# Making the per-layer gate's products of p at the beginning of the kernel and keeping them in DRAM

**Trace summary.** How to read it: one execution, slowest core, us unless ns; L and a number is a source line. 1 busy time by engine, 2 the same in 40 slices (tenths; PEclk the granted TensorE clock), 3 DMA queues, 4 the chain that set the end, 5 groups by cost and what they waited for, 6 DMA issues and landing times. The chain is left out here.

```text
span 3669.7 us, 45868 instructions
## 1 busy us (share of the span) xinstructions
PE 3450.8 (94%) x18249; PEld 2856.6 (78%) x18249; DVE 2273.2 (62%) x2946; ACT 1577.4 (43%) x1963; POOL 861.0 (23%) x398
## 2 busy tenths in 40 slices
PE   6999999999999999999999889999787899999996
PEld 4666777677778778878887767777676899999996
DVE  3334446636347676656764654545766899999996
ACT  3244443334321343331114433343545677777674
POOL 3111111111212345544422211111222122112210
PEclk9999999999999999999999999999998899999998
DMA  3111113132465223345531123132642999999996
GB/s 131 41 46 58 58 61 113 64 136 103 151 212 171 89 86 112 107 174 194 194 128 58 43 93 130 67 115 85 188 153 95 383 376 380 383 378 380 377 383 239
DMA packets 128135, 617.98 MB, mean 168 GB/s; under 512 B 14450, under 2 KB 14842, under 8 KB 103091
## 3 DMA queue, kind: packets, MB, share of 16 engines
q1 hardware_dynamic: 123170, 597.73, 44.0%
q0 software_dynamic: 4608, 16.78, 1.7%
q10 hardware_dynamic: 144, 0.52, 0.1%
HBM read 515.95 MB, written 99.00 MB: 168 GB/s over the span
## 5 line engine op out<-in xcount | busy, mean ns | idle before, releaser
L264 PE MATMUL bank<-XH,WH 128*128 128x512 f32 (+1 forms) x2312 | 928.3, 401 | 49.8 <-ACT stg L2323 8.6
L266 PE MATMUL bank<-XH,WL 128*128 128x512 f32 (+1 forms) x2312 | 901.4, 390 | 0.0
L265 PE MATMUL bank<-XL,WH 128*128 128x512 f32 (+1 forms) x2312 | 899.9, 389 | 0.0
L252 POOL TENSOR_TENSOR WL<-WR,WH 128x1024 fp32r<-128x1024 f32 (+1 forms) x179 | 411.4, 2299 | 1802.6 <-ACT WH L244 1802.6
L264 PEld LDWEIGHTS bank<-XH,WH 128*128 128x128 f32 x2312 | 438.2, 190 | 181.5 <-issue 46.0
L265 PEld LDWEIGHTS bank<-XL,WH 128*128 128x128 f32 x2312 | 439.2, 190 | 95.0 <-issue 6.8
L266 PEld LDWEIGHTS bank<-XH,WL 128*128 128x128 f32 x2312 | 438.3, 190 | 90.8
L244 ACT ACTIVATE WH<-WR 128x1024 fp32r<-128x1024 f32 (+1 forms) x179 | 175.4, 980 | 547.0 <-PE bank L266 532.3
L3534 DVE TENSOR_TENSOR EL<-ER,EH 128x2816 fp32r<-128x2816 f32 x120 | 369.3, 3083 | 4.1 <-POOL warm L3777 4.1
L3529 ACT ACTIVATE EH<-ER 128x2816 fp32r<-128x2816 f32 x120 | 306.4, 2562 | 151.1 <-PE bank L3595 89.5
L3593 PE MATMUL bank<-EH,WH 128*128 128x352 f32 x1024 | 335.4, 328 | 1.5 <-DVE WL L3695 1.5
(11 more groups left out here) (593 smaller groups left out, 6047.1 us busy)
## 6 DMA issues: line engine op xcount, KB each, us to landing
ER<-in_wu_dram SPq DMA_DIRECT2D x48, 1408.0 KB, 9.2
ER<-in_wd_dram SPq DMA_DIRECT2D x40, 1408.0 KB, 9.6
WR<-in_w_in_dram SPq DMA_DIRECT2D x89, 512.0 KB, 4.5
ER<-in_wg_dram SPq DMA_DIRECT2D x32, 1408.0 KB, 8.0
WR<-in_w_ff_dram SPq DMA_DIRECT2D x64, 512.0 KB, 4.6
aq<-in_w_ada_dram SPq DMA_DIRECT2D x48, 512.0 KB, 3.6
res<-in_wg_dram SPq DMA_DIRECT2D x16, 1408.0 KB, 8.8
res<-in_wu_dram SPq DMA_DIRECT2D x16, 1408.0 KB, 8.3
```

Of the source, the lines that this page charges most:

```text
L252: e.tensor_tensor(WL[:, n % 2 * 1024:n % 2 * 1024 + m], raw, hi.bitcast(F32), ALU.subtract).then_inc(*w_lo.up("w_lo", n))
L264: e.matmul(bank[bk][:, 0:b - a], whi, xhi, start=k == 0, stop=False)
L265: e.matmul(bank[bk][:, 0:b - a], whi, xlo, start=False, stop=False)
L266: mm = e.matmul(bank[bk][:, 0:b - a], wlo, xhi, start=False, stop=k == K - 1)
```

**Starting point.**

| | before |
|---|---|
| time, median of 3 runs | 3670.72 us (3668.02 to 3674.21) |
| profiled execution | 3671.55 us, span 3669.7 us |
| mean granted TensorE clock | 0.978 |
| TensorE matmuls busy | 3450.8 us (94%) |
| VectorE busy | 2273.2 us (62%) |
| ScalarE busy | 1577.4 us (43%) |
| GpSimd busy | 861.0 us (23%) |
| HBM read, written | 515.95 MB, 99.00 MB |

**Computes.**

```python
def first_block(x, p, ...):
    h = rmsnorm(x, g_mix[l])
    u = h @ w_in[l]                      # 1024 -> 7.5k columns: the first gemm, 60 tiles of 128 columns
    ...                                  # four mixers, output product, feed-forward
    ple_gate = jax.nn.sigmoid(rmsnorm(x, g_ple[l]) @ w_ple_gate[l])     # 1024 x 1024
    x = x + (p[l] @ w_ple[l]) * ple_gate                                # p: 1024 x 256, w_ple: 256 x 1024
    return rmsnorm(x, g_final)
# the second block follows
```

**Patch.** The 16 products of p (8 output chunks, 2 halves of tokens each) leave the gate stage. At the beginning, pT and the first half of `w_ple` are loaded ahead of x, split, and six products are made before the norm's sum over the partitions, two after it, and eight between the chunks of the first weight tile. ScalarE and VectorE copy them out of PSUM to eight slots, and they are stored to a DRAM scratch `D_p` of 4 MB. In the gate stage `pw` is loaded from `D_p`, and the eight tiles of `w_ple_gate` follow one another. Two further things differ at the beginning: the norm's factor stays in PSUM (banks 6 and 7) instead of `r0` in SBUF, and ScalarE's table for Ln is called for before the squares.

```diff
--- before.py
+++ after.py
@@ -161,6 +161,7 @@
     D_h = scratch("D_h", [T, 1024])
     D_m5 = scratch("D_m5", [1, 1024])
     D_acc = scratch("D_acc", [T, 1024])
+    D_p = scratch("D_p", [8, 128, T])
     D_f = scratch("D_f", [32, 128, T])
 
     par = sb("par", NPAR)
@@ -215,8 +216,7 @@
     tiles = [(I["w_in"][m], 8) for m in range(60)]
     tiles += [(I["w_branch"][m], 4) for m in range(32)] + [(I["w_out"][m], 8) for m in range(8)]
     tiles += [(I["w_ff2"][t], 8) for t in range(32)]
-    PLE = [(0, 0), (1, 0), (0, 1), (0, 2), (0, 3), (1, 1), (0, 4), (0, 5), (0, 6), (0, 7)]
-    tiles += [(I["w_ple" if two else "w_ple_gate"][m], 8) for two, m in PLE]
+    tiles += [(I["w_ple_gate"][m], 8) for m in range(8)]
     order2 = [7, 9, 10, 11, 1, 3, 4, 0, 8, 2, 5, 6, 12, 13, 14, 17, 18, 21, 22, 15, 16, 19, 20, 23, 24, *range(25, 29)]
     N_IN2 = len(tiles)
     tiles += [(I["w_in2"][m], 8) for m in order2] + [(I["w_out2"][m], 8) for m in range(8)]
@@ -310,45 +310,139 @@
 
     c0 = ExitStack()
     sq = sb("sq", 2 * T, c=c0)
-    r0 = sb("r0", T, c=c0)
+    PH, PL, pT = sb("PH", 2 * T, F32R, c0), sb("PL", 2 * T, F32R, c0), sb("pT", 2 * T, c=c0)
+    WPH, WPL, WPR = sb("WPH", 2048, F32R, c0), sb("WPL", 2048, F32R, c0), sb("WPR", 1024, c=c0)
+    p_slots = sb("p_slots", 4 * 512, c=c0)
     c0.close()
+    p_slot = [*(pT[:, half(i)] for i in range(4)), *(p_slots[:, half(i)] for i in range(4))]
+    d_mla = [dma_sem(f"mla{i}") for i in range(4)]
+    d_dt, d_y = dma_sem("dt_out"), [dma_sem(f"y_out{i}") for i in range(4)]
+    d_p = dma_sem("p_in")
+    d_po, d_wp = d_mla + d_y, d_dt
+    a0_pe = sem("pe_first")
     d_par, d_x = dma_sem("par"), [dma_sem(f"x{i}") for i in range(4)]
     a0_act, a0_dve, a0_pool = sem("act_first"), sem("dve_first"), sem("pool_first")
 
     def first_sp(e):
         e.dma_start(par, I["par"]).then_inc(*d_par.up())
         e.dma_start(con, I["con"][:, 0:NCON1]).then_inc(*d_par.up("par"))
+        e.dma_start(pT, I["pT"]).then_inc(*d_p.up("pT"))
+        p_load(e, 0)
         for j in range(4):
             e.dma_start(res[:, 2 * j * T:(2 * j + 2) * T].rearrange("p (a t) -> p a t", a=2),
                         I["xT"][2 * j:2 * j + 2].rearrange("a p t -> p a t")).then_inc(*d_x[j].up("x", j))
+        p_load(e, 1)
         for n in range(3):
             w_load(e, n)
+        for i in range(16):
+            e.wait_ge(*on("p.ev", i))
+            e.dma_start(D_p[i // 2][:, half(i % 2)], p_slot[i % 8]).then_inc(*d_po[i % 8].up("p.out", i))
+
+    def p_load(e, q):
+
+        if q:
+            e.wait_ge(*on("p.wlo", q - 1))
+        e.dma_start(WPR, I["w_ple"][q]).then_inc(*d_wp.up("p.w", q))
+
+    def p_bank(i):
+        return (2, 3, 4, 5, 0, 1)[i] if i < 6 else 2 + (i - 6) % 4
+
+    def p_pe(e, i):
+
+        h, bk = i % 2, p_bank(i)
+        if i % 8 == 0:
+            e.wait_ge(*on("p.wlo", i // 8))
+            e.wait_ge(*on("p.lo", 3))
+        e.wait_ge(*on.bank(bk, "p.ev", i))
+        for k in range(2):
+            o = (i // 2 * 2 + k) * 128
+            whi, wlo = WPH[:, o:o + 128], WPL[:, o:o + 128]
+            xhi, xlo = xs(T, PH, PL)(k, h * 512, h * 512 + 512)
+            e.matmul(bank[bk][:, :], whi, xhi, start=k == 0, stop=False)
+            e.matmul(bank[bk][:, :], whi, xlo, start=False, stop=False)
+            mm = e.matmul(bank[bk][:, :], wlo, xhi, start=False, stop=k == 1)
+        mm.then_inc(*a0_pe.up("p.mm", i))
+
+    def first_k(e, h, k):
+
+        c = 8 * h + k
+        if c in (2, 4, 6, 8, 10, 12, 14, 15):
+            p_pe(e, 8 + c // 2 - 1 if c < 15 else 15)
+        e.wait_ge(*on("a0.lo", h, k))
+
+    def p_free(e, i):
+        e.wait_ge(*on("p.mm", i))
+        e.wait_ge(*(on("p.out", i - 8) if i >= 8 else on("p.lo", 3)))
+
+    def p_hi(e, q):
+        e.wait_ge(*on("p.w", q))
+        e.activation(WPH[:, q * T:q * T + T], WPR, AF.Copy).then_inc(*a0_act.up("p.whi", q))
+
+    def p_lo(e, q):
+        e.wait_ge(*on("p.whi", q))
+        e.tensor_tensor(WPL[:, q * T:q * T + T], WPR, WPH[:, q * T:q * T + T].bitcast(F32), ALU.subtract).then_inc(
+            *a0_pool.up("p.wlo", q))
+
+    def p_ev_act(e, i):
+        p_free(e, i)
+        e.activation(p_slot[i % 8], bank[p_bank(i)][:, :], AF.Copy).then_inc(*a0_act.up("p.ev", i))
 
     def first_pe(e):
+        for i in range(6):
+            p_pe(e, i)
         e.wait_ge(*on("par"))
         e.wait_ge(*on("a0.sum", 7))
-        rstd_pe(e, acq, T, (0, 1), ("a0",))
+        for h in range(2):
+            e.wait_ge(*on.bank(6 + h, "a0.x", h, 7))
+            e.matmul(bank[6 + h][:, :], ones, acq[:, half(h)], start=True, stop=True).then_inc(*pe_norm.up("a0", "sum", h))
+        for i in range(6, 8):
+            p_pe(e, i)
 
     def first_act(e):
+        e.wait_ge(*on("pT"))
+        for h in range(4):
+            e.activation(PH[:, half(h)], pT[:, half(h)], AF.Copy).then_inc(*a0_act.up("p.hi", h))
+        p_hi(e, 0)
+        e.wait_ge(*on("par"))
+        e.activation(warm, cn("eps"), AF.Ln).then_inc(*act_norm.up())
         for j in range(8):
             e.wait_ge(*on("x", j // 2))
             if j > 2:
                 e.wait_ge(*on("a0.sum", j - 2))
             dst = acq if j == 0 else sq[:, j % 2 * T:j % 2 * T + T]
             e.activation(dst, xc(j), AF.Square).then_inc(*a0_act.up("a0.sq", j))
+            if j >= 5:
+                p_ev_act(e, j - 5)
+        p_ev_act(e, 3)
         w_split_hi(e, 0)
-        w_split_hi(e, 1)
-        e.wait_ge(*on("par"))
-        rstd_act(e, r0, 1024, T, (0, 1), ("a0",))
+        for h in range(2):
+            e.wait_ge(*on("a0", "sum", h))
+            e.activation(bank[6 + h][:, :], bank[6 + h][:, :], AF.Ln, scale=1.0 / 1024, bias=cn("eps")).then_inc(
+                *act_norm.up("a0", "mean", h))
+        for h in range(2):
+            e.wait_ge(*on("a0", "mean", h))
+            e.activation(bank[6 + h][:, :], bank[6 + h][:, :], AF.Exp, scale=-0.5).then_inc(*act_norm.up("a0", "rstd", h))
+        p_hi(e, 1)
         for h in range(2):
             for j in range(8):
                 e.wait_ge(*on("a0.x", h, j))
                 o = j * T + h * 512
                 e.activation(XH[:, o:o + 512], xc(j)[:, half(h)], AF.Copy).then_inc(*a0_act.up("a0.hi", h, j))
+                c = 8 * h + j
+                if c >= 5 and c % 2:
+                    p_ev_act(e, 8 + (c - 5) // 2)
+                if c == 6:
+                    w_split_hi(e, 1)
+        for i in (14, 15):
+            p_ev_act(e, i)
         e.wait_ge(*on("par"))
         e.activation(cf, pr("cc", 0, 16), AF.Tanh, scale=0.5).then_inc(*a0_act.up("a0.cf"))
 
     def first_dve(e):
+        for h in range(4):
+            e.wait_ge(*on("p.hi", h))
+            e.tensor_tensor(PL[:, half(h)], pT[:, half(h)], PH[:, half(h)].bitcast(F32), ALU.subtract).then_inc(
+                *a0_dve.up("p.lo", h))
         for j in range(1, 8):
             e.wait_ge(*on("a0.sq", j))
             if j > 1:
@@ -362,11 +456,14 @@
                 e.tensor_tensor(XL[:, o:o + 512], xc(j)[:, half(h)], XH[:, o:o + 512].bitcast(F32),
                                 ALU.subtract).then_inc(*a0_dve.up("a0.lo", h, j))
 
+        for i in range(4, 8):
+            p_free(e, i)
+            e.tensor_copy(p_slot[i], bank[p_bank(i)][:, :]).then_inc(*a0_dve.up("p.ev", i))
         for h in range(2):
             e.wait_ge(*on("a0", "rstd", h))
             for j in range(8):
                 xj = xc(j)[:, half(h)]
-                e.scalar_tensor_tensor(xj, xj, pr("g_mix", j), r0[:, half(h)], ALU.mult, ALU.mult).then_inc(
+                e.scalar_tensor_tensor(xj, xj, pr("g_mix", j), bank[6 + h][:, :], ALU.mult, ALU.mult).then_inc(
                     *a0_dve.up("a0.x", h, j))
                 if j:
                     low(h, j - 1)
@@ -376,14 +473,17 @@
         e.tensor_scalar(cf, cf, 0.5, None, ALU.mult).then_inc(*a0_dve.up("a0.cv"))
 
     def first_pool(e):
+        p_lo(e, 0)
         w_split_lo(e, 0)
-        w_split_lo(e, 1)
+        p_lo(e, 1)
         for h in range(2):
             for j in range(1, 8, 2):
                 o = j * T + h * 512
                 e.wait_ge(*on("a0.hi", h, j))
                 e.tensor_tensor(XL[:, o:o + 512], xc(j)[:, half(h)], XH[:, o:o + 512].bitcast(F32),
                                 ALU.subtract).then_inc(*a0_pool.up("a0.lo", h, j))
+                if h == 0 and j == 7:
+                    w_split_lo(e, 1)
 
 
     cM = ExitStack()
@@ -399,7 +499,7 @@
         for m in range(60):
             for h in range(2):
                 e.wait_ge(*on.bank(h, "ip", m, h))
-                at_k = (lambda k: e.wait_ge(*on("a0.lo", h, k))) if m == 0 else None
+                at_k = (lambda k: first_k(e, h, k)) if m == 0 else None
                 for _ in gemm_steps(e, m, xs(T), h * 512, h * 512 + 512, h, h == 1, at_k):
                     yield 2 * m + h
                 yield 2 * m + h + 1
@@ -483,8 +583,6 @@
     UNITS = [(a, qb) for qb in range(8) for a in range(2)]
```

(82 more changed lines are left out.)

**Effect.** The kernel needs nearly the same time, 0.45% less.

| | before | after |
|---|---|---|
| time, median of 10 runs | 3670.09 us (3666.11 to 3677.4) | 3653.07 us (3646.62 to 3663.13) |
| ratio to before | | 0.9955 (95% interval 0.9947 to 0.9964) |
| profiled execution, its span | 3671.55, 3669.7 us | 3646.62, 3644.7 us |
| TensorE matmuls busy | 3450.8 us | 3441.1 us |
| mean granted TensorE clock | 0.978 | 0.977 |

The medians are 17.0 us apart; the ratio and its interval put the gain at 16.5 us, between 13.2 and 19.5.

The account below looks back on a forecast made before the run. It took TensorE to bound the gate stage and to have idle time at the beginning: 22.3 us gained, less 3.9, 1.5 and 1, plus 1, is 17 us gained, so 3653.7 us, 8 times in 10 between 3647 and 3663.

Parts of the forecast that it names:

- The gate stage gives back 22.3 us, at the pace of 0.232 us a matmul: Gate stage: TensorE busy 109.45 of 112 us, so dropping p's 96 products at 0.232 us apiece saves 22.3 us.
- Reading 4 MB back hides: Gate stage: reading the products back, 4 MB at a DMA share of 0.18, should hide.
- 1.5 MB ahead of x costs 3.9 us: Beginning: pT and w_ple's first tile load ahead of x; 3 MB took 7.7 us, so 1.5 MB takes 3.9.
- VectorE's copies cost 1.5 us: Beginning: VectorE copies four products, two only after the norm's sum, before its first scaling: about 1.5 us more.
- the table load for Ln gives back 1: Beginning: the table load for Ln leaves the path, giving back roughly 1 us.
- The first weight tile's stretch stays even, but for 1 us of blocking order: First gemm: 96 matmuls need 22.3 us of TensorE against the stretch's 22.8; perhaps 1 us lost to blocking order.
- the 0.63 us that the prediction quotes: Beginning: one matmul's time at 28.52 us, quoted as a sign that matmuls there may not run at full pace.
- The strongest way to end slower, all 96 at 0.37 us on the path: Beginning: 96 products neither fill gaps nor run full pace, 35.5 us on the path; 17 us lost, 3688 us; slower 0.03.

**Why the prediction was right, and which of its terms were off.**

The main cause of the measured 17.0 us is one: 96 matmuls left a stage that TensorE bounds, for a beginning in which TensorE was idle until 18.80 us and had room after it. The gate stage went from 115.2 to 91.5 us, 23.7 less. The beginning, up to the second weight tile, went from 50.3 to 57.0 us, 6.7 more. The difference is 17.0. Each part was also measured by itself: with the new gate stage alone (4 MB of other data read in place of the products) the kernel took 23.1 us less than before (18.3 to 27.9), and with the new beginning alone, the products made there and a second time in the gate stage, 9.2 us more (5.1 to 12.8). Together that is 13.9 us, inside the 13.2 to 19.5 of the whole change. The agreement to a tenth is chance: the same new beginning cost 8.3 us instead of 6.7 in another execution.

The prediction said 3653.7 us, 17 us less; measured were 3653.07 and 17.0. The mechanism of the gain was right. That the number is so close is luck: a gain 1.4 us too small and a cost 1.3 us too small cancelled, and within the cost larger errors did. The 6.7 us are made up of 4.3 by which the norm's sum begins later, 1.8 less for the sum itself, 0.7 more from there to the first scaling, 1.5 more from there to x's first matmul, and 2.0 more for the first weight tile.

- **The gate stage gives back 22.3 us, at the pace of 0.232 us a matmul.** The mechanism was right, the size 1.4 us too small: 23.7 measured, in all five kernels that have the new stage (91.5 us each, against 115.1 to 115.4 in the three with the old one). TensorE's busy time in the stage fell by 22.6 us, from 112.65 to 90.03. The other 1.1 us was idle time of TensorE ahead of p's matmuls in before, which the trace showed at their line and the sum left out.
- **Reading 4 MB back hides.** Right. The eight loads landed in 4.1 to 9.7 us and nobody waited for them, at a DMA share of 0.27.
- **1.5 MB ahead of x costs 3.9 us.** Right in kind and size. With those two loads alone put ahead of x in the kernel before, the norm's sum began 3.7 us later (22.49 against 18.80); after, 4.3 us later.
- **VectorE's copies cost 1.5 us and the table load for Ln gives back 1.** Both terms were off, and their sum of 0.5 came near the measured 0.7. In before the table load ran from 19.10 to 20.38 us beside the norm's sum, and ScalarE then still waited 0.28 us for TensorE, so it was not on the path and its move gave back nothing there: from the end of the sum to the Exp 2.0 us pass in both kernels. What the load would cost behind the shorter sum if it had not been moved, no run shows. The copies cost about 0.7 us: the first scaling comes 0.7 us after the Exp begins in before (24.58 to 25.25), 1.4 us in after (27.05 to 28.45), held by the copy of the eighth product. What the prediction lacked is that the sum's own four matmul passes fell from 3.75 to 1.95 us, since TensorE now comes to them from matmuls at the full pace and not from idling. So the first scaling was 3.2 us late where the prediction had 4.4.
- **The first weight tile's stretch stays even, but for 1 us of blocking order.** This step failed: from the first scaling to the second weight tile 28.6 us pass instead of 25.1, 3.5 more. Two costs and an unforeseen help hide in it.
  - First, 1.5 us ahead of x's first matmul: GpSimd's subtraction for the second tile of w_ple ran beside VectorE's first subtraction for x, which took 2.17 us instead of 0.69. With that tile split earlier it took 0.69 and the first matmul of x began at 30.89 instead of 32.20 us.
  - Second, 2.0 us in the tile. The sum gave all 96 matmuls the pace of 0.232 us, 22.3 us. But TensorE idled for 4.4 us ahead of x's first matmul, the granted clock fell from 1.00 to 0.50 (2.4 to 1.2 GHz), and ten matmuls took 4.4 us, 0.43 apart, where 21 fitted into the 4.4 us behind them: 2.1 us lost. Before had such slow matmuls too, twelve from 27.53 us on, and the 0.63 us that the prediction quotes is one of them; there VectorE, busy for 21.9 of the tile's 22.8 us, set the pace. A last wait of 0.59 us for ScalarE to empty a PSUM bank comes on top. With the second tile split early and the products moved up so that two fill the idle time, the clock stayed at 1.00 and the second weight tile began at 52.69 instead of 57.03 us. So 4.3 us, in one execution of each, hang on how the work is ordered there.
  - Third, the help: the change moved the norm's factor to PSUM, which the prediction passed over. Put back to SBUF, the scaling took 1192 ns instead of 739 and the stretch 3.4 us more.
- **The strongest way to end slower, all 96 at 0.37 us on the path.** Not seen. No row gives the 0.37. The slow matmuls were 0.43 us apart, but there were only seven of them ahead of the norm's sum, while x was still on its way, and ten at the head of the first weight tile.

The neighbour and the PSUM effect go together with what the Trainium skill states in "SBUF — State Buffer", section "Who interferes with whom": a VectorE instruction with two SBUF inputs contends with a GpSimd instruction that reads SBUF, and one with at most one SBUF input, outside the 2-port perf modes, doesn't. The traces agree: the scaling with one tensor in PSUM took 739 ns beside GpSimd, with both in SBUF 1192, and about 710 with both in SBUF and GpSimd idle; the subtraction with both in SBUF took 0.69 us alone and 2.17 beside GpSimd. The half clock after idling goes with what the Trainium skill states in "TensorE: Matmul & The Clock Gate", section "What's actually happening": a gate passes 1.2 GHz when TensorE is idle and 2.4 GHz when it is busy. The rows agree, at 0.50 and 1.00 of the granted clock.

The two profiled executions are 25.0 us apart, 8 us more than the medians. That excess is not shown to be the change's: the code between the second weight tile and the gate is the same in all eight kernels, and its duration varied from 1922.2 to 1931.7 us, with the profiled executions of after and before at its two ends. Nearly all of these 9.5 us is TensorE's busy time for the same matmuls (1881.0 against 1872.1 us). What sets this scatter stays open.

**What to carry to other kernels.**

Work that depends on nothing computed (here an input times a weight) is worth moving from a stage that TensorE fills to one where TensorE waits, and its gain is read from the full stage's pace, the idle time ahead of it included: 23.7 us here. Its price is read engine by engine at the new place: the bytes put ahead of what the path waits for (3.7 us for 1.5 MB), whom the added splits run beside, and whether TensorE still falls idle just before the stretch that it will then bound. Compare two single profiled executions stage by stage, as an unchanged stage alone may differ by more than a change is worth.

**What the runs showed of the hardware that was not expected.**

- A VectorE subtraction of 128x512 with both operands in SBUF took 2.17 us, three times its 0.69, when a GpSimd subtraction of 2.35 us ran beside it; in the kernel with the norm's factor in SBUF it took 2.72 us. Scaling x with its factor in PSUM took 739 ns beside GpSimd, in SBUF 1190.
- During an idle time of 4.4 us the granted clock fell to 0.50, which cost TensorE's next ten matmuls 2.1 us (4.4 us against 10 x 0.23). After 2.92 us of idling it was 0.50 as well. With the idle time in that place cut to 0.70 us it stayed at 1.00.
- Near the start of an execution the profile's granted clock does not tell the pace: it shows 1.00 from 27.50 to 33.60 us of before, where 12 matmuls ran 0.43 us apart, and from 12.80 to 16.00 us of after, where seven took 3.2 us. The distance of the matmuls is the surer sign.
- The norm's sum over the partitions, four passes of 128x512, took 3.75 us when TensorE came from idling and 1.95 us right behind other matmuls.
